# A hybrid recurrent trunk on eight cores: two token halves kept feature-major, with the mixer of one half issued between the FFN units of the other

### What does this kernel compute?

```python
D_MODEL, SEQ, D_FF, CHUNK = 1024, 2048, 2816, 64
def swiglu(x, w_in, w_out):
    gate, up = jnp.split(x @ w_in, 2, axis=-1)
    return (jax.nn.silu(gate) * up) @ w_out
def trunk(x, ...):
    for layer in range(2):
        x = x + 0.5 * swiglu(rmsnorm(x, norm_ffn1[layer]), ffn1_w_in[layer], ffn1_w_out[layer])
        h = rmsnorm(x, norm_mix[layer])
        if layer == 0:                       # h @ ab_w_in: 3,592 columns
            o_a, s_a = hgrn2_mixer(...)      # per 64 tokens: (q k^T masked) v + q S ; S = diag(f) S + k^T v
            o_b, buf, s_b = mamba2_mixer(...)# conv of width 4, silu, SSD with exp(cum_i - cum_j), gated rmsnorm
            x = x + jnp.concatenate([o_a, o_b], -1) @ ab_w_out
        else:                                # h @ gla_w_in: 3,088 columns
            o_c, s_c = gla_mixer(...)        # as HGRN2, with a low-rank gate
            x = x + o_c @ gla_w_out
        x = x + 0.5 * swiglu(rmsnorm(x, norm_ffn2[layer]), ffn2_w_in[layer], ffn2_w_out[layer])
    return rmsnorm(x, norm_final), all final states
```

### What was edited?

The whole program is replaced. Tokens are split into half A (1,024 prompt tokens) and half B (1,024 prompt tokens and the 64 sample tokens). Everything is feature-major: the host hands over x transposed and the weights packed in the order in which they are loaded, the result is transposed back on the host. The norm is a matmul with ones over squares, and an Exp of -0.5 Ln; no transposes of x are left. x of one half is in SBUF for the FFN (`X`), that of the other goes through DRAM (`xd`) and a second buffer (`XS`) for the mixer. An FFN stage works on one half and so loads its weights twice in all. Every engine's program is a generator that yields between units, and `in_turn` interleaves the units of a mixer and of an FFN at a fixed ratio. A head's block of 512 tokens is spread over three ticks (front, core, finish), so that consecutive blocks overlap. FFN matmuls use PSUM banks 0 to 3, mixers banks 4 to 7.

```diff
-# before: every stage over all tokens, one after the other, e.g. on TensorE
-    pe_norm(0); pe_ffn(0); pe_norm(1); [per block of 512: 4 heads, SSD, out]; pe_norm(2); pe_ffn(1); ...
+FT = [[(0, 512), (512, 512)], [(0, 384), (384, 384), (768, 320)]]       # FFN token blocks of half A, half B
+FST = [(0, 0, 0, 1, "in", "xd"), (1, 0, 0, 1, "in", "xd"), (0, 1, 0, 3, "xd", ""), (0, 0, 1, 4, "", "xd"),
+       (1, 1, 0, 3, "xd", ""), (1, 0, 1, 4, "", "xd"), (0, 1, 1, 6, "xd", "y"), (1, 1, 1, 6, "xd", "y")]
+                                                                        # half, ffn1 or ffn2, layer, ...
+def in_turn(m, f, nm, nf):
...
+def windows(ffn, n0, hg, sd, hs, ss, ou, gl, gs):
+    alone(n0(0))
+    in_turn(n0(1), ffn(0), N0B_SLOTS, f_units(0))
+    in_turn(chain(hg(0), sd(0), ou(0)), ffn(1), HG_SLOTS + SD_SLOTS + ou_slots(0), f_units(1))
+    in_turn(chain(hg(1), sd(1), hs(), ss(), ou(1)), chain(ffn(2), ffn(3)), ...)
+    in_turn(chain(gl(0), ou(2)), chain(ffn(4), ffn(5)), GL_SLOTS + ou_slots(2), f_units(4) + f_units(5))
+    in_turn(chain(gl(1), gs(), ou(3)), ffn(6), GL_SLOTS + GS_SLOTS + ou_slots(3), f_units(6))
+    alone(ffn(7))
+def pe_ffn(e, fs):
+    for g in range(2):
+        for jl in range(11):
+            for t, (t0, n) in enumerate(FT[hf]):
+                for k, done in ((0, ffG), (1, ffU)):
+                    if G >= 4:
+                        e.wait_ge(*FREE[G - 4])
+                    for c in range(8):
+                        m = e.matmul(PS[G % 4][:, 0:n], lhsT=Wi[i % NWI][:, k, c, :], rhs=H[hf][:, c, t0:t0 + n], ...)
+                yield
+        for d in range(8):
+            for t, (t0, n) in enumerate(FT[hf]):
+                for jl in range(11):
+                    m = e.matmul(PS[G % 4][:, 0:n], lhsT=Wu[i % NWO][:, jl, :], rhs=aT[:, jl, t0:t0 + n], ...)
+                yield
+    # then ones x H (squares) -> PS, ACT Ln, Exp -> FRS, DVE X * gain * FRS -> H
+# the SSD, 8 tiles of 128 tokens for each half
+def pe_sd(e, hf):          # HG_SLOTS = 100, SD_SLOTS = 82, a tile has 5 slots
+    for h in range(8):
+        m = e.matmul((PC1, PC2)[h // 4][...128 columns], lhsT=DA[:, ti * 8 + h:ti * 8 + h + 1].to_broadcast([128, 128]), rhs=tri, ...)
+    ... # 4 float32 transposes of CONVX, 2 + 2 matmuls on BT, CT
+    yield; yield; yield
+    for h in range(8):     # intra- and inter-chunk outputs
+        e.matmul(out, lhsT=XDT[:, h * 64:(h + 1) * 64], rhs=WB[:, h, :], start=True, stop=False)
+        m = e.matmul(out, lhsT=MSB[:, h * 64:(h + 1) * 64], rhs=CTe[:, h, :], start=False, stop=True)
+def act_sd(e, hf):
+    e.activation(out=MSB, in_=MS, func=AF.Copy)
+    yield
+    for h in range(8):
+        m = e.activation(out=EB[:, h, :], in_=..., func=AF.Relu, scale=-1.0, bias=CUM[:, ti * 8 + h:ti * 8 + h + 1])
+    e.activation(out=EB, in_=EB, func=AF.Exp, scale=-1.0)                # 1,024 columns
+    for g in range(2):
+        e.activation(out=ECB[:, 4 * g:4 * g + 4, :], in_=(PC1, PC2)[g]..., func=AF.Exp)
+    e.activation(out=BTOK, in_=PC0b[:, 512:768], func=AF.Copy)
+    yield                  # the FFN units issued between have a Silu each
+def dve_sd(e, hf):         # per tile: CBm, XDT | XEND, 2x WB, 2x CTe | MS decay, MS add, Y add
...
+def dve_ou(e, k):          # mixer output, in blocks of 512: XS += PSUM, scale into H
...
```

More of the change, by code:

```diff
@@ L68, with seq @@
[L68 to L71, removed]
+def seq(fmt, n):
+    return " ".join(fmt % ((i,) * fmt.count("%")) for i in range(n))
+def in_turn(m, f, nm, nf):
+    for _ in f:
+        nf -= 1
+    for _ in m:
+        nm -= 1
+    assert nm == 0 and nf == 0
@@ new lines, in alone, with chain, nt_of, f_units @@
+def alone(g):
+    for _ in g:
+        pass
+def chain(*gens):
+    for g in gens:
+        yield from g
+def nt_of(fs):
+    return len(FT[FST[fs][0]])
+def f_units(fs):
+    return (2 * (22 // 2 + 8) + 1) * nt_of(fs)
+P_BASE = [sum(22 * nt_of(i) for i in range(fs)) for fs in range(NFS + 1)]
+O_BASE = [sum(16 * nt_of(i) for i in range(fs)) for fs in range(NFS + 1)]
+S_BASE = [sum(nt_of(i) for i in range(fs)) for fs in range(NFS + 1)]
+G_BASE = [sum(61 * nt_of(i) for i in range(fs)) for fs in range(NFS + 1)]
@@ new lines @@
+MCH = mixer_chunks()
+MWI = {key: i for i, key in enumerate(MCH)}
+VCH = [("v", 0, 0), ("v", 0, 1), ("v", 1, 0), ("v", 1, 1), ("v", 2, 0), ("v", 2, 1)]
+VCH += [("gv", k, h) for k in range(3) for h in range(4)]
+VWI = {key: i for i, key in enumerate(VCH)}
+NWI, NWO, NMW = 4, 3, 6
+OU_NB = [2, 3, 2, 3]
+MO_BASE = [8 * sum(OU_NB[:k]) for k in range(5)]
+MN_BASE = [5 + sum(OU_NB[:k]) for k in range(5)]
+HS_UNITS = [(h, 0, 16) for h in range(4)]
+GS_UNITS = [(h, s, 8) for h in range(4) for s in (0, 8)]
@@ new lines, in su_d @@
+def su_d(n):
+    out = ["w0"]
+    for k in range(n):
+        if k + 1 < n:
+            out.append("w%d" % (k + 1))
+        out += ["m%d" % k] + ["a%d_%d" % (k, i) for i in range(4)]
+    return " ".join(out)
+HC_P, HC_A = "kt sc u0 u1 o g sq", "eg en ee kt c0 hc sq g l e"
+C_D_ = "qd ki ke sm " + seq("s%d", 8)
+GC_P, GC_A = "q k kt sc v0 u0 v1 u1 g0 g1 o sq", "eg en ee kt v0 c0 v1 g0 hc g1 sq0 sq1 l e"
+SB_P = "dt x0 x1 x2 x3 cu x4 x5 x6 x7"
+SB_A = "x0 d1 d2 x1 x2 s0 x3 s1 x4 s2 x5 s3 x6 s4 x7 s5 s6 s7"
@@ L128, in build_program @@
+    xd = [nc.dram_tensor("xd%d" % i, [128, 8, HTOK[i]], F32, kind="Internal").ap() for i in range(2)]
     with contextlib.ExitStack() as st:
@@ new lines, in build_program @@
+        SSb = [rb(9120 + 256 * i, 512) for i in range(2)]
+        Ys = rf(9632, 256).rearrange("p (c n) -> p c n", c=4)
+        Zs = rf(9888, 256)
+        SQ2 = rb(10144, 256)
+        RSq = rf(10272, 128)
+        CVO = rf(10400, 384)
+        ld_wi = [sem("ld_wi%d" % i) for i in range(NWI)]
+        ld_wo = [sem("ld_wo%d" % i) for i in range(NWO)]
+        ld_mw = [sem("ld_mw%d" % i) for i in range(NMW)]
+        ld_wv, ld_gk, ld_c = sem("ld_wv"), sem("ld_gk"), sem("ld_c")
+        ld_x = [sem("ld_x%d" % i) for i in range(3)]
@@ new lines, in take_over, with h_ready_f, h_ready_m @@
+        def take_over(e, stage):
+            for s, value in END[stage]:
+                e.wait_ge(s, value)
+        def h_ready_f(e, fs, t):
+            if fs == 0:
+                e.wait_ge(*mnD.v(t, "c7"))
+            elif fs == 1:
+                e.wait_ge(*mnD.v(2 + t, "c7"))
+            elif fs in (3, 5):
+                e.wait_ge(*fnD.v(S_BASE[fs - 1] + t, "c7"))
+            else:
+                e.wait_ge(*mnD.v(MN_BASE[{2: 1, 4: 2, 6: 3, 7: 4}[fs]] - 1, "c7"))
+        def h_ready_m(e, k):
+            e.wait_ge(*fnD.v(S_BASE[(0, 1, 3, 5)[k] + 1] - 1, "c7"))
@@ new lines, in x_store, with sp_ffn @@
+        def x_store(e, fs):
+            hf, _, _, _, _, dst = FST[fs]
+            for t, (t0, n) in enumerate(FT[hf]):
+                e.wait_ge(*fnD.v(S_BASE[fs] + t, "c7"))
+                e.dma_start(out=(yout if dst == "y" else xd)[hf][:, :, t0:t0 + n], in_=X[:, :, t0:t0 + n]).then_inc(st_x, 16)
+        NSX = [sum(nt_of(j) for j in range(fs + 1) if FST[j][5]) for fs in range(NFS)]
+        def sp_ffn(e, fs):
+            hf, _, _, _, src, _ = FST[fs]
+            if fs > 0 and FST[fs - 1][5]:
+                x_store(e, fs - 1)
+                e.wait_ge(st_x, 16 * NSX[fs - 1])
+            if fs > 0 and src:
+                if src == "xd":
+                    e.wait_ge(st_xs, 16 * sum(OU_NB[:{2: 1, 4: 2, 6: 3, 7: 4}[fs]]))
+                for t, (t0, n) in enumerate(FT[hf]):
+                    e.dma_start(out=X[:, :, t0:t0 + n], in_=(xin if src == "in" else xd)[hf][:, :, t0:t0 + n]).then_inc(ld_x[t], 16)
+            for _ in range(f_units(fs)):
+                yield
@@ new lines, in wv, with proj, proj64 @@
+        def wv(e, key):
+            e.wait_ge(ld_wv, 16 * (VWI[key] + 1))
+        def proj(e, key, hf, t0, n, out):
+            w = mw(e, key)
+            for c in range(8):
+                m = e.matmul(out, lhsT=w[:, c, :], rhs=H[hf][:, c, t0:t0 + n], start=(c == 0), stop=(c == 7))
+            return m
+        def proj64(e, key, out, first):
+            w = mw(e, key)
+            for c in range(8):
+                m = e.matmul(out, lhsT=w[:, c, :], rhs=H[1][:, c, 1024:1088], start=(c == 0 and first), stop=(c == 7), skip_group_check=True)
+            return m
@@ new lines, in vproj, with n0_tiles @@
+        def vproj(e, hf, t0, out):
+            for t in range(2):
+                for c in range(8):
+                    m = e.matmul(out[:, t * 256:t * 256 + 256], lhsT=H[hf][:, c, t0 + t * 128:t0 + t * 128 + 128], rhs=Wv[:, c, :],
+                                 start=(t == 0 and c == 0), stop=(c == 7), skip_group_check=True)
+            return m
+        def n0_tiles(part):
+            return [(0, t, t0, n) for t, (t0, n) in enumerate(FT[0])] if part == 0 else [(1, 2 + t, t0, n) for t, (t0, n) in enumerate(FT[1])]
@@ new lines, in build_program, with pe_n0 @@
+        N0B_SLOTS = 14
+        def pe_n0(e, part):
```

(181 more changed lines are left out.)

3244 lines of the change are left out of this document (1869 added, 1375 removed).

### Where does the old version spend its time?

The page is one execution under the profiler, slowest core; times in us unless marked ns, Lnnn a source line. Parts: engine busy times, 40 slices in busy tenths (PEclk is TensorE's granted clock), DMA queues, the critical chain, the costliest instruction groups (busy, mean ns, idle before and its releaser), DMA issues.

```text
span 4971.6 us, 52639 instructions; the slowest of 8 cores (4948.8 to 4971.6 us)
## 1 busy us (share of the span) xinstructions
PE 3171.1 (64%) x17524; PEld 1558.6 (31%) x17524; DVE 1538.3 (31%) x2971; ACT 1243.9 (25%) x2686; POOL 445.1 (9%) x539
## 2 busy tenths in 40 slices
PE   1999934344444443344999799994455454239997
PEld 0444422122122222222444344442222222124443
DVE  1222234424334334333222322223322323332224
ACT  2201143233232232223101220114332322241012
POOL 0001001010000110100101000101011110111000
PEclk9999956566566665555999899996666666559998
DMA  7325123043232342554323131404254342753221
GB/s 122 30 18 58 14 18 39 4 43 32 24 29 24 36 26 20 87 104 71 35 37 39 28 30 18 54 3 41 26 56 43 39 44 46 123 104 36 36 29 70
DMA packets 556148, 215.83 MB, mean 43 GB/s; under 512 B 484736, under 2 KB 527632, under 8 KB 555888
## 3 DMA queue, kind: packets, MB, share of 16 engines
q0 software_dynamic: 486784, 158.63, 30.9%
q1 hardware_dynamic: 62576, 53.24, 3.8%
q10 hardware_dynamic: 6528, 0.58, 0.2%
HBM read 344.33 MB, written 26.69 MB: 75 GB/s over the span
## 4 chain that ended last, share of the span: by engine, by line
PE 57%; DVE 16%; ACT 11%; issue 9%; DMA 5%; SPq 2%; DVEq 1%; ACTq 0%; POOL 0%; POOLq 0%
PE ps L467 13%; PE ps L446 13%; PE ps L453 13%; PE ps L475 6%; PE ps L571 3%; DVE aT L1205 2%; ACT Wo L892 2%; PE ps L525 1%; PE ps L627 1%; DVE aT L1285 1%; DMA Wr<-ab_w_in 1%; PE ps L518 1%; ACT hT L869 1%; ACT junk L858 1%; DVE hn L1159 1%
## 5 line engine op out<-in xcount | busy, mean ns | idle before, releaser
L446 PE MATMUL ps<-hT,Wr 128*128 128x512 bf16 (+1 forms) x3520 | 706.8, 344 | 0.0
L453 PE MATMUL ps<-hT,Wr 128*128 128x512 bf16 (+1 forms) x3520 | 703.2, 343 | 0.0
L467 PE MATMUL ps<-Wo,aT 128*128 128x512 bf16 x2992 | 648.0, 379 | 0.0
L1174 DVE TENSOR_TENSOR aT<-sg,ps 128x512 bf16<-128x512 f32 (+1 forms) x440 | 260.0, 594 | 992.7 <-PE ps L453 987.7
L878 ACT ACTIVATE sg<-ps 128x512 f32<-128x512 f32 (+1 forms) x440 | 229.9, 523 | 1339.2 <-PE ps L446 1339.2
L475 PE MATMUL ps<-hT,Wr 128*128 128x512 bf16 (+3 forms) x1480 | 377.9, 426 | 189.6 <-DVE Wo L1219 78.5
L446 PEld LDWEIGHTS ps<-hT,Wr 128*128 128x128 bf16 x3520 | 303.3, 98 | 338.1 <-issue 8.3
L453 PEld LDWEIGHTS ps<-hT,Wr 128*128 128x128 bf16 x3520 | 303.2, 98 | 335.5 <-issue 5.7
L467 PEld LDWEIGHTS ps<-Wo,aT 128*128 128x128 bf16 x2992 | 293.6, 99 | 350.8 <-issue 3.4
L1181 DVE SCALAR_TENSOR_TENSOR X<-ps,X 128x512 f32<-128x512 f32 (+1 forms) x272 | 187.9, 691 | 460.8 <-PE ps L467 460.8
L426 PE MATMUL ps<-ident_sb,hn 128*128 128x128 bf16 (+1 forms) x816 | 96.4, 294 | 314.0 <-DVE hn L1159 207.3
(11 more groups left out here) (269 smaller groups left out, 2986.6 us busy)
## 6 DMA issues: line engine op xcount, KB each, us to landing
Wr<-ffn_w_in POOLq DMA_DIRECT2D x176, 256.0 KB, 5.2
Wr<-ab_w_in POOLq DMA_DIRECT2D x140, 256.0 KB, 6.5
Wr<-gla_w_in POOLq DMA_DIRECT2D x120, 256.0 KB, 5.5
Wo<-ffn_w_out POOLq DMA_DIRECT2D x8, 2816.0 KB, 19.9
Wr<-ab_w_out POOLq DMA_DIRECT2D x40, 256.0 KB, 5.0
Wr<-gla_w_out POOLq DMA_DIRECT2D x40, 256.0 KB, 4.7
X<-xp SPq DMA_DIRECT2D x16, 512.0 KB, 15.2
aT<-gs SPq DMA_DIRECT2D x4, 2048.0 KB, 13.9
```

What stands on the lines that cost most here:

```text
L446: i = e.matmul(PS[bg][:, 0:n], lhsT=Wr[w % 8][:, c, :], rhs=hT[:, c, t0:t0 + n], start=(c == 0), stop=(c == 7))
L453: i = e.matmul(PS[bg + 1][:, 0:n], lhsT=Wr[(w + 1) % 8][:, c, :], rhs=hT[:, c, t0:t0 + n], start=(c == 0), stop=(c == 7))
L467: i = e.matmul(PS[bo][0:r, :], lhsT=aT[:, jl, tt * 128:tt * 128 + r], rhs=Wo[:, jl, dh * 512:(dh + 1) * 512], start=(jl == 0), stop=(jl == ...
L1174: e.tensor_tensor(out=aT[:, jl, t0:t0 + n], in0=sg[p % 2][:, 0:n], in1=PS[5 + (p % 2) * 2][:, 0:n], op=ALU.mult).then_inc(ff_m.at(p, "mul" ...
```

### What were the times without the change?

| before | us |
|---|---|
| median of 3 runs | 4973.38 (4971.03 to 5070.47) |
| span of the profiled execution, slowest core | 4971.6 |
| PE busy | 3171.1 (64%) |
| DVE busy | 1538.3 (31%) |
| ACT busy | 1243.9 (25%) |
| POOL busy | 445.1 (9%) |

### What was predicted before the run?

TensorE bounds the first FFN, chains of waits the mixers; afterwards the sum goes by TensorE: 2010 (FFN matmuls) + 650 (its other work) + 360 (holes) + 60 (start and end) = 3080 us, range 2880 to 3360 us.

### Faster or slower?

Run time went down by 21.3%.

| | before | after |
|---|---|---|
| device time, slowest core | 4972 us | 3913 us |
| profiled execution, span | 4971.6 us | 3911.2 us |
| ratio, with 95% interval | | 0.787 (0.785 to 0.789) |

The kernel became faster by 21%, 1059 us (the profiled executions differ by 1060 us); forecast were 3080 us with 2880 to 3360 us.

The account below looks back on a forecast made before the run.

Parts of the forecast that it names:

- The main step: In the mixers: issuing FFN units of the other half between their waits takes those waits off the path; 3080 us predicted.
- start, last norm and store: At the kernel's ends: loading the first half of x, the last norm and the store add 60 us.
- The first term: FFN matmuls on TensorE: 1949 us for 2,048 tokens become 2010 us for 2,112 tokens.
- The second: TensorE's work outside the FFN matmuls: about 1010 us at a clock near 0.6, put at 650 us at full clock.
- the third: Holes where FFN filling falls short: SSD tiles, convolutions, samples' state units, window of the first mixer half; 360 us allowed.
- the SSD tile: In the SSD, 16 tiles: a chain of 18 us each against 11 to 14 us of TensorE work.
- the removed transposes: On TensorE outside the FFN matmuls: the change removes the transposes of x, some 100 us.
- DVE and ACT don't limit: On DVE and ACT: work stays at 1300 to 1500 us, so they limit only in places.
- The forecast's way to the slow side: On in-order engines: late mixer steps stop FFN units, clock near 0.6 throughout, some 5100 us; unlikely, slower by over 2% 0.025.
- Two sums of the working: TensorE's work: 3171 us less FFN matmuls and transposes given as about 1010 us; slow side with holes as some 5100 us.

### Why was the prediction wrong?

**The main step failed.** It said that the change takes the mixers' waits off the path by issuing FFN units of the other half between them. In the code that was timed, the function `in_turn` runs the FFN generator to its end and then the mixer's: nothing is issued between. TensorE's pauses are still 1021 us (3911 us of span, 2890 us busy), where the forecast had 420 us, and most of them lie in the mixers, where it is busy 96 of 194 us in HGRN2 and 109 of 216 us in the SSD. A word in a description and a name were taken for what the loop does. With true alternation put into that one function the kernel took 3518 us instead of 3913 us: 395 us of the missing 833 us are this step. That the kernel became faster, as forecast, doesn't speak for the forecast's mechanism: another one did it.

**The rest of the miss is the size of the sum, even where the units alternate.** The four terms of the forecast, against the alternating kernel:

| us | forecast | measured with true alternation |
|---|---|---|
| FFN matmuls | 2010 | 2037 |
| TensorE's other work, at full clock | 650 | 765 |
| pauses in the four pairs of mixer and FFN | 360 | 620 |
| start, last norm and store (measured: the pauses outside the pairs) | 60 | 95 |
| sum | 3080 | 3517 |

The first term held. The second was too small: TensorE's granted clock was 0.97 only in the window with two FFNs for one GLA, where it was busy 647 of 690 us, and 0.85 to 0.88 in the three others, where it was busy 72 to 76% of the time; the forecast took full speed for all. The largest miss is the third. It isn't the SSD tile: the forecast gave it 18 us against 11 to 14 us of TensorE work, and the alternating kernel takes 18 to 20 us for one, with TensorE busy 13 us (the changed kernel takes 13.8 us, from 834.6 to 848.4 us). What the forecast put at nothing are the waits where stages meet: with alternation, 64 us in which an FFN's first matmul waits for the norm ahead of it, and 69 us for the mixers' weights from DRAM. HGRN2's transposes add 51 us, the state units of the samples 57 us; the 360 us were not split, so whether it had these too small can't be said.

The stretched SSD tile shows how the two queues hold each other up. With alternation TensorE has FFN matmuls from 621.57 us on, and the next tile's first row of matmuls, whose last input from DVE is there at 623.24 us, starts at 626.44 us. The FFN's Silu waits on ScalarE for its matmuls until 630.50 us, and the tile's Relus, ready at 628.4 us, start behind it at 630.89 us. ScalarE's tables are a small part: the FFN's Silu needs 60 table loads instead of 8, but the whole kernel 148 instead of 114, and 34 more at 1.28 us are 44 us on an engine that is busy 31% of the time.

**Where the time came from.** The forecast put the gain down to overlap between stages and priced the removed transposes at 100 us of TensorE work. Between the two profiled executions 1060 us went. The FFNs gave nothing (1925 to 1953 us). The main cause is that the mixers' own chains became shorter, 827 us with the samples: SSD 714 to 456 us, GLA 733 to 474 us, HGRN2 552 to 387 us, samples 418 to 273 us. In GLA and HGRN2 most of it is the order of the recurrence. Before, every chunk of 64 tokens made a round over TensorE, DVE, ACT and back, in HGRN2 1.50 us each, eight in a row; after, eight products are made first, then eight updates run on DVE alone at 0.43 us, then one copy, and TensorE has projections of the same block to do beside the updates. With the old order put back, and the blocks of a head (512 tokens each) not overlapped, these two mixers took 1291 us; with the new order, blocks still not overlapped, 978 us; as changed, 861 us. So the order gave 313 us (GLA 214, HGRN2 99), the shorter chain and the projections beside it together, and the overlap of blocks 117 us, all of it in HGRN2. With both put back the two mixers stand at 1291 us, against 1285 us before: what else was changed in them gave nothing on balance, with GLA 57 us shorter than before and HGRN2 63 us longer. In HGRN2 up to 72 us can be table loads on ScalarE, which only the order without overlap needs; then that much less is the overlap's own share. The prediction named chains of waits as what bounds the mixers, which is right, but counted only on hiding them, not on shortening them. What gave the samples' 145 us was not tested.

**The norms.** Before, Square, transposes and evictions stood between stages with TensorE nearly idle (16 of 52 us busy). Leaving five of them out of the kernel before saved 264 us of the 272 us that they span. Now sums of squares are a few matmuls with ones and start on the last FFN outputs; start, norms and end went from 433 to 122 us. Of that, 48 us came back in the output stages, which contain the norm and the trip of x through DRAM, and 28 us in the FFN stages, which contain the rest of the norms.

**The SSD** was not tested by a run. The chain of waits of the kernel before, over one tile of 128 tokens, says where its 30.5 us went (start us, us, engine, line; only the pieces at which the parts below begin or end):

```profile
1562.29 0.69 DVE aT L1305
...
1570.72 0.11 ACT aT L988
...
1577.44 0.61 DVE aT L1291
1578.18 2.06 PE ps L627 x2
1580.34 0.70 DVE aT L1294
1581.12 0.64 ACT aT L1009
...
1583.36 2.06 PE ps L627 x2
1585.51 0.70 DVE aT L1294
1586.30 0.64 ACT aT L1009
1587.10 0.70 DVE Wo L1298
```

Skip, gate, norm and transposes take 8.4 us (1562.3 to 1570.7), once per tile; dt and its sums 3 us, and two groups of heads go one after the other through DVE, TensorE, DVE, ACT for 10.4 us (1577.4 to 1587.8). After, the tile has 13.8 us: gate, norm and dt are done once for four tiles, and the decays of all eight heads come from one row of matmuls (3.75 us) and one Exp of 1,024 columns (1.06 us). That this is what gave the 258 us is read from the two traces, not shown by a run.

**What held.** DVE and ACT don't limit: 1331 us and 1051 us busy (1300 to 1500 us were forecast, so ACT has still less). The FFN matmuls were forecast at 2010 us and are 1907 us: a gate or up matmul on 512 columns takes 0.220 us of busy time (618.3 / 2816) instead of 0.239; why was not tested. The forecast's way to the slow side, with late mixer steps that stop the FFN units behind them and a clock near 0.6 throughout, could not come in a kernel that alternates nothing; with true alternation late steps do hold FFN units up, but the mean clock is 0.91. In the changed kernel it is 0.86, and the FFN matmuls that follow a mixer at 0.66 to 0.85 have 0.99 (3641 to 3867 us for the last of them, its norm and store left out). Two sums of the working don't come out: 3171 less 2010 and 100 us is 1061 us and not 1010 us, and 2660 us at 0.6 with 420 us on top are 4850 us and not 5100 us. By the Trainium skill, "TensorE: Matmul & The Clock Gate", section "Loop structure matters more than you think", whether matmuls stay warm is determined by the loop nest. The trace agrees: the same HGRN2 matmuls (554 to 560 in a window) ran at a granted clock of 0.78 with overlapped blocks, at 0.65 without, and at 0.60 with the chunk-by-chunk order, and their busy time rose from 96 to 118 to 143 us.

### What carries over to other kernels?

Before pricing an overlap, write down for one engine the first ten units that the loop really issues; a schedule is what the generator's loop does, not its name. A recurrence over chunks should be split so that only the recurrent operation itself stays in the chain (all products first, updates on one engine, one copy), and independent matmuls of the same block put beside the updates: that was worth 313 us here, against 117 us for overlapping whole blocks. When two in-order programs are alternated, expect the sum of both to be filled only where the filler outweighs the chain (TensorE busy 647 of 690 us with two FFNs to one GLA half, 448 of 620 us with one FFN to a GLA half and its samples), price the chain longer than it is alone (18 to 20 us for an SSD tile of 13.8 us), and give the places where stages meet a term of their own.

### What was not expected of the hardware?

A table load costs the next activation only itself. In the kernel with the blocks in series and the old chunk order a Silu ends at 643.75 us, the load starts at 643.76 us and the next activation at 645.06 us, 1.30 us later:

```profile
643.15 0.60 ACT L921 ACTIVATE R<-ps 128x512 f32<-128x512 f32 x1
643.76 1.28 ACT L934 ACT_TABLE_LOAD   x1
...
645.06 0.60 ACT L934 ACTIVATE R<-ps 128x512 f32<-128x512 f32 x1
```

The Trainium skill, "ScalarE activation tables: per-element evaluation and per-set limits", section "What a function is on this engine", puts two functions in different sets one load of 1283 ns apart; this trace agrees.

In the round of one HGRN2 chunk over three engines, in the kernel before, the instructions run 0.35 (DVE), 0.31 (ACT) and 0.14 + 0.28 us (TensorE, start of the output matmul to the end of the update product), 1.08 of 1.50 us; 0.42 us are hand-overs between the engines. And loading all FFN weights twice cost nothing visible: none of TensorE's waits for a DMA is for an FFN weight, neither in the changed kernel nor with alternation, and 194 MB on GpSimd's queue instead of 159 MB took 30.9% of the DMA engines' time as before, of a span 1060 us shorter, in 72,752 packets instead of 486,784.
